# Attention masks moved from a GpSimd addition to the bias tables into a 16-row TensorE product in the score accumulators

### Which function is being tuned?

```python
col_ok = (band_cols[:, None, :] >= win_lo) & (band_cols[:, None, :] < win_lo + NA_WIN_W)
...
bias = rpb[:, row_idx[None, None, :, None], col_idx[:, :, None, :]]
s_loc = jnp.einsum('bhcqd,bhicjd->bhcqij', q_blk, k_band).astype(jnp.float32) + bias
s_loc = jnp.where(col_ok[:, :, None, :], s_loc, -jnp.inf)
s_ctx = jnp.einsum('bhcqd,bhnd->bhcqn', q_blk, kh_c).astype(jnp.float32)
p = jax.nn.softmax(jnp.concatenate([s_loc.reshape(s_loc.shape[:4] + (n_loc,)), s_ctx], -1), axis=-1)
```

### What does the change do?

The first layer's and the second layer's 64 mask additions on GpSimd are gone, and so is the semaphore by which VectorE waited for them; VectorE now waits for the DMA of the bias half itself. A table `per_query` of 16 rows by 128 columns is made of pieces of the identity, once at partition 0 and once at partition 64, by two VectorE copies in each layer: column q holds a one in row q modulo 16. TensorE multiplies it with the first 16 rows of the mask of the band (rows 64 to 79 for the second head) and accumulates the product, 128 queries by 256 local keys, on the local scores of each head: two more products for each pair with local keys.

```diff
         masks = Region(max(r.at, vlat_at + (NT - NCT) * 512))(NBAND, LOC)
+        per_query = Region(ARENA_W - P)(P)
+        assert vlat_at + (NT - NCT) * 512 + NBAND * LOC <= ARENA_W - P
...
                             kb = nk[rows, c, CTX:T].rearrange("p (r w) -> p r w", w=GRID_W)[:, :, BAND_LO[b]:BAND_LO[b] + BAND]
-                            e.matmul(bank[:, 0:LOC], nq[rows, c, at:at + P], kb, start=True, stop=True)
+                            e.matmul(bank[:, 0:LOC], nq[rows, c, at:at + P], kb, start=True, stop=False)
+                        if p == 0:
+                            e.wait_ge(sem("L.masks_loaded"), 16)
+                            e.wait_ge(sem("L.per_query_set"), 2)
+                        for rows, bank in heads:
+                            query = slice(rows.start, rows.start + QB)
+                            e.matmul(bank[:, 0:LOC], per_query[query, :], masks[query, b, :], start=False, stop=True)
...
-                e.wait_ge(sem("L.masks_loaded"), 16)
-                for n in range(2 * NBAND):
-                    e.wait_ge(sem(f"L.bias_loaded{n % 2}"), 16 * (n // 2 + 1))
-                    for q in range(4):
-                        ins = e.tensor_tensor(biasb[:, n % 2, q, :], biasb[:, n % 2, q, :], masks[:, n // 2, :], ALU.add)
-                    ins.then_inc(sem("L.bias_ready"), 1)
                 meet(e, "pool")
...
                 meet(e, "dve")
 
+                for at in (0, DH):
+                    query = slice(at, at + QB)
+                    e.tensor_copy(per_query[query, :].rearrange("p (a b) -> p a b", b=QB),
+                                  ident[query, query].unsqueeze(1).to_broadcast([QB, P // QB, QB])).then_inc(sem("L.per_query_set"), 1)
...
                     if b < NBAND:
-                        e.wait_ge(sem("L.bias_ready"), half + 1)
+                        e.wait_ge(sem(f"L.bias_loaded{half % 2}"), 16 * (half // 2 + 1))
                         local = psum[:, at:at + 2, 0:LOC]
```

### Where does the old version spend its time?

The page is one execution under the profiler, slowest core; times in us unless marked ns, Lnnn a source line. Parts: engine busy times, 40 slices in busy tenths (PEclk is TensorE's granted clock), DMA queues, the critical chain, the costliest instruction groups (busy, mean ns, idle before and its releaser), DMA issues.

```text
span 4508.8 us, 46149 instructions
## 1 busy us (share of the span) xinstructions
PE 3795.1 (84%) x11600; PEld 1777.1 (39%) x11600; DVE 3211.2 (71%) x8355; ACT 805.7 (18%) x2178; POOL 1504.9 (33%) x1425
## 2 busy tenths in 40 slices
PE   7998798888888888888888769988888888888876
PEld 3435554433333333333333335455443333333332
DVE  3106857788878888888888742075888888888885
ACT  2002411211111111111111121033221111111111
POOL 1110104444444444444444410011344444444442
PEclk8998999999999999999999989979999999999999
DMA  7632129999999999999999951123899999999997
GB/s 276 219 115 63 66 112 378 421 410 415 415 414 415 414 411 412 411 408 412 414 413 418 411 229 57 54 78 124 343 421 411 415 413 413 399 418 412 411 415 331
DMA packets 243604, 1486.22 MB, mean 330 GB/s; under 512 B 24961, under 2 KB 49793, under 8 KB 72689
## 3 DMA queue, kind: packets, MB, share of 16 engines
q0 software_dynamic: 191232, 1385.58, 75.1%
q1 hardware_dynamic: 52208, 98.79, 6.4%
HBM read 1477.87 MB, written 2.21 MB: 328 GB/s over the span
## 4 chain that ended last, share of the span: by engine, by line
PE 36%; DMA 26%; DVE 17%; issue 16%; POOL 3%; ACT 1%; DVEq 1%; SPq 0%; POOLq 0%; ACTq 0%; PEldq 0%
DMA arena<-in_updown,arena 25%; PE psum L840 12%; PE psum L812 5%; PE psum L643 4%; PE psum L658 3%; PE psum L782 3%; POOL arena L1181 3%; DVE arena L1572 2%; PE psum L663 2%; DVE arena L1581 2%; DVE arena L1541 1%; DVE arena L1546 1%; PE psum L737 1%; DVE arena L1544 1%; PE psum L591 1%
## 5 line engine op out<-in xcount | busy, mean ns | idle before, releaser
L840 PE MATMUL psum<-arena 128*128 128x512 f32 x5120 | 2426.3, 610 | 523.4 <-DVE arena L1572 522.0
L1181 POOL DMA_INDIRECT arena<-in_updown,arena x1280 | 1416.3, 1106 | 2084.6 <-PE psum L840 1684.5
L1581 DVE CUSTOM_DVE_ANT_0 arena<-arena 128x1024 bf16<-128x1024 f32 x1280 | 1567.6, 1225 | 428.1 <-DMA arena<-in_updown,arena 392.5
L840 PEld LDWEIGHTS psum<-arena 128*128 128x128 f32 x5120 | 906.6, 190 | 1961.7 <-DVE arena L1572 1182.6
L1085 ACT ACTIVATE arena<-arena 128x1 f32<-128x1 f32 x1280 | 258.8, 203 | 2684.5 <-DVE arena L1581 2683.2
L1572 DVE TENSOR_SCALAR arena<-CN,arena 128x128 f32<-128x128 f32 x1280 | 446.5, 349 | 121.5 <-PE psum L840 98.3
L812 PE MATMUL psum<-arena 128*128 (+1 forms) x1280 | 292.8, 382 | 5.6 <-DVE arena L1478 5.6
L812 PEld LDWEIGHTS psum<-arena 128*128 128x128 f32 x1280 | 245.3, 192 | 73.0 <-issue 43.1
L1175 POOL TENSOR_TENSOR arena<-arena 128x256 f32<-128x256 f32 x64 | 48.7, 792 | 602.0 <-DMA arena<-in_bias 602.0
L643 PE MATMUL psum<-arena 128*128 128x512 f32 (+1 forms) x672 | 241.4, 517 | 2.5 <-DMA arena<-in_w_in 2.5
L643 PEld LDWEIGHTS psum<-arena 128*128 128x128 f32 x672 | 128.4, 194 | 120.1 <-issue 108.2
(11 more groups left out here) (195 smaller groups left out, 2564.9 us busy)
## 6 DMA issues: line engine op xcount, KB each, us to landing
arena<-in_ada_w POOLq DMA_DIRECT2D x40, 1024.0 KB, 5.4
arena<-in_updown,arena POOLq DMA_INDIRECT x1280, 12.7
arena<-in_wq SPq DMA_DIRECT2D x16, 1024.0 KB, 18.5
arena<-in_w_in SPq DMA_DIRECT2D x6, 2048.0 KB, 9.6
arena<-in_w_in SPq DMA_DIRECT2D x24, 512.0 KB, 3.9
arena<-in_ada_w SPq DMA_DIRECT2D x4, 2048.0 KB, 14.2
arena<-in_bias SPq DMA_DIRECT2D x16, 512.0 KB, 3.9
arena<-in_w_out SPq DMA_DIRECT2D x2, 4096.0 KB, 12.9
```

Of the source, the lines that this page charges most:

```text
L840: mm = e.matmul(ps[hf][:], diag[:, k % 2, :], ring[k % RING][:, D + hf * 512:D + (hf + 1) * 512], start=False, stop=False, skip_group_chec ...
L1181: e.indirect_dma_start(ring[k % RING], None, updown, bass.IndirectOffsetOnAxis(ap=idx16[:, k:k + 1], axis=0)).then_inc(sem(f"rows{k % RING ...
L1581: e.tensor_tensor_reduce(prod[:, k % 2, :], ring[k % RING][:, 0:D], u, 1.0, 0.0, ALU.mult, ALU.add, dots[:, k:k + 1]).then_inc(sem("L.dot_ ...
```

### What were the times without the change?

| | |
|---|---|
| median of three runs | 4511.37 us (4511.09 to 4517.05) |
| profiled execution: time, span | 4510.56 us, 4508.8 us |
| mean granted TensorE clock | 0.976 |
| PE busy | 3795.1 us (84%) |
| DVE busy | 3211.2 us (71%) |
| ACT busy | 805.7 us (18%) |
| POOL busy | 1504.9 us (33%) |
| of that L1175, the mask additions | 48.7 us, 64 of them, 792 ns each |

### Did it help?

The edit cost 0.52% of the run time.

The changed kernel took 4538.35 us (median of five runs, 4532.85 to 4539.22) against 4511.37 us (also five runs, 4510.03 to 4517.05). The medians lie 27.0 us apart; the ratio over all runs is 1.0052, with an interval of 1.0041 to 1.0063. The change made the kernel slower.

A forecast was written before the change was run, and what follows sets the result against it. In late pairs no engine is full; a loop through VectorE, TensorE and ScalarE sets the pace. Cost of 9.7 us less 9.4 us gain is +0.3, called +1 with the lower clock: 4512 us, range 4503 to 4521.

The forecast's parts named there:

- 0.7 us for products at the lower clock: Whole forecast: a little added for products that meet the lower clock, taking the sum from +0.3 us to +1.
- the scores are inside the loop which paces the late pairs: Later pairs of a layer: VectorE, TensorE and ScalarE form the pacing loop; whatever the scores gain in length, it gains.
- The price of the mask products, 0.54 us for two heads: Scores on TensorE: two added products per pair priced like the local scores, 0.54 us for both heads; 9.7 us in all.
- the 18 pairs that I counted: Of 32 pairs, ten covered by mLSTM work and each layer's first two issued early; 18 left, paying 9.7 us.
- the two heads might not overlap: Mask products: the heads' products take twice as long, 19.4 us against 9.4, giving 4521.5 us; slower had chance 0.12.
- the first two pairs of each layer cost nothing as they are issued early: First two pairs of each layer: issued early, so left out of the 18 pairs that pay for mask products.
- the crowded pairs hide longer scores: First pairs, where VectorE also normalises mLSTM heads: it has no idle time, so longer scores stay hidden; six and four pairs.
- The gain from removing GpSimd's additions, 9.4 us: Attention stages: VectorE runs slower beside GpSimd's additions; removing them gains about 4.7 us per layer, 9.4 us in all.
- 4.4 us of gain: Crowded pairs: part of the gain from removing GpSimd's additions, estimated at 1.1 us each for two halves per layer.

### Why was the prediction wrong?

Main cause: the mask products themselves. With them left out, and everything else of the change in place, the kernel took 4508.76 us, 29.6 us less than with them. In the traces the stretch of scores on TensorE, summed over the 32 pairs with local keys, grew from 40.0 to 72.0 us, 0.84 us a pair at full clock and more at the lower one, and most of it was on the path.

The forecast was 9.7 us of cost less 9.4 us of gain, with 0.7 us for products at the lower clock. Between the traces without and with the mask products the stages differ by 14.2 us in the late pairs (priced at 9.7), 7.7 us in the sums of the last mLSTM head, ahead of which the first two pairs of a layer stand (priced at nothing), 5.5 us in the crowded pairs, where VectorE also normalises the mLSTM heads (priced at nothing), and 3.9 us in the mLSTM stages, which hold no mask product (not priced, the cause open): 31.3 us. The removed additions gave back 4.5 us and not 9.4. That is the 26.8 us by which the stages grew. The failed steps are these terms; two of them, the pairs put at nothing, were a wrong mechanism and not only a wrong size.

- **That the scores are inside the loop which paces the late pairs: right.** The scores of a pair grew from 1.06 to 1.90 us, and the loop from 4.38 to 5.22 us, the same 0.84. The late pairs took 6.3 us longer in the first layer and 6.2 in the second, after what the removed additions gave back there.

- **The price of the mask products, 0.54 us for two heads: too small.** I took it from the distance between two groups that both have 64 rows (the rows of a product are the partitions that it sums over), one of them next to 128-row transposes, and gave the 16-row group the same. For the 18 pairs that I counted this is 15.1 us and not 9.7. The late pairs of three kernels fit a simple sum instead: a group for two heads takes 0.43 us, plus 0.1 us for each neighbour with another number of rows. Transposes have 128 rows, scores 64, the mask products 16, so the changed order 128, 64, 16, 64, 128 has four changes where there were two, each paid once on either side: 0.43 + 2 x 0.2 = 0.83 us. With mask products of 64 rows (zeros in the 48 others) the pair grew by 0.43 us and the kernel took 4521.31 us, 17.0 us less than with 16 rows. With the 16-row products put first, three changes, the pair grew by 0.64 us and the kernel took 4528.31 us, 10.0 us less. The arithmetic in these two kernels is at least that of the changed one. So both added changes together cost about 17 of the 27 us, give or take 4, and leaving out one of them gave back 10. At full clock they are 0.4 us a pair, 13 us in all; the granted clock was higher in several stages of both kernels, so a part of the 17 and the 10 goes with the clock. In the trace it looks like this: the weight load of a group stood idle for 0.33 us, put down to "issue", when the group ahead of it was one of scores or masks with another number of rows (0.17 us behind the transposes), while the load of a group with the same rows ran under the products ahead of it. The Trainium skill, page TensorEngine Tiling (Array Packing), section Key Properties, states that changing the tiling mode drains TensorE, and changing only the tile does not. The trace agrees: the two heads, on different rows but with as many of them, overlap, and the change from 64 to 16 rows costs.

- **That the two heads might not overlap, my way to the slower side, with 4521.5 us: not what happened.** They overlapped. With 64 rows the products of both heads, four instructions of 256 columns, together took 0.43 us, less than the 0.59 us from the start of four transposes of 128 columns to the next group. The measured time lies 17 us above the 4521.5 us, and slower came by the other terms.

- **That the first two pairs of each layer cost nothing as they are issued early: wrong.** Early is not hidden. In TensorE's order they stand right ahead of the sums of the last mLSTM head, and VectorE has nothing else to do until those are there. From the first scores to the first sum it was 1.93 us before and 5.78 us after in the first layer, 3.72 and 6.62 us in the second. Without the mask products of these pairs the kernel took 4530.92 us, 7.4 us less.

- **That the crowded pairs hide longer scores: right in part only.** With 64-row mask products these stages took 36.8 and 26.4 us, against 37.8 and 26.1 us without any: hidden, though at a higher granted clock (0.91 and 0.87 against 0.77 and 0.74). With 16 rows they took 40.3 and 29.1 us. They ran at a granted clock of 0.79 and 0.71, partly at 1.2 GHz (0.83 and 0.78 in the kernel before), and there the scores of a pair took 3.47 us, where it had been 2.01 us at the same clock. VectorE was also not quite without idle time in the kernel before: it waited 0.7 us for the exponential in each layer's crowded stretch, and 4.7 us in the changed kernel. One such wait before:

```profile
484.45 0.16 DVE L1438 RECIPROCAL arena<-arena 128x1 f32<-128x1 f32 x1 [0.67 <-ACT arena L1025]
```

  And the same place in the changed kernel:

```profile
487.80 1.23 PE L709 MATMUL psum<-arena 64*128 64x256 f32 x4
...
488.96 1.22 PE L715 MATMUL psum<-arena 16*128 16x256 f32 x4
...
490.11 1.23 PE L717 MATMUL psum<-arena 64*128 64x256 f32 x4
...
491.27 1.11 PE L745 MATMUL psum<-CN,arena 128*128 128x128 f32 x4
...
493.72 0.16 DVE L1445 RECIPROCAL arena<-arena 128x1 f32<-128x1 f32 x1 [1.63 <-ACT arena L1033]
```

  Transposes of 1.11 us, 0.66 elsewhere, mark the lower clock; at the end VectorE has stood idle for 1.63 us. These stages took 2.0 and 2.5 us longer than before.

- **The gain from removing GpSimd's additions, 9.4 us: the slowing was sized well, its worth was not.** VectorE's busy time in these stages did fall by 10.9 us without them (271.95 to 261.06 us), and a normalisation takes 0.49 us where one beside an addition took 0.99. The Trainium skill, page GPSIMD Engine Reference, section Specifications, states that GpSimd shares its SBUF interfaces with VectorE; the trace agrees. But the stages shortened by only 4.5 us, and the medians of the whole kernel by 3.5 us (4512.29 to 4508.76, with an interval that touches zero). In the late pairs, 3.6 us of VectorE's time brought 1.7 us, as it waits for the exponential anyway. In the crowded pairs, where I had counted 4.4 us of gain, 4.8 us brought 1.0: its waits for the exponential grew in place of the work.

What stays open: the mLSTM stage of the second layer took 2.1 us longer though nothing in it was lengthened, at a lower mean clock (67.6 against 65.5 us, at a granted clock of 0.76 against 0.81). And the part of the span outside these stages, which no edit touches, differed among the traces by up to 8 us (4179.1 to 4187.5 us), so the single terms add up to the time of a kernel only within a few us. Each kernel has one trace, so how much the clock of a stage varies from one execution to the next is not known.

### What carries over to other kernels?

When a small product is put between others on TensorE, price it with its neighbours: count how often the number of rows changes along the order, with a cost for each change read from the trace, and try padding a small contraction with zero rows to the size of its neighbours where that removes a change. Work that is issued early is free only if nothing waits for what stands behind it in the same engine's order. A slowed engine gives back only what it is waited for: take the slowing from its busy time, and the worth from the wait that ends last in each stage.

### What did the runs show of the hardware that I had not expected?

Padding a product from 16 rows to 64, four times the rows, made it faster between groups of 64 rows: 0.63 us to 0.43 us for two heads of 256 columns, and the kernel by 17.0 us. At 1.2 GHz such groups took 0.85 us between equals and 1.15 us between groups of other rows.

The mean clock of one stage with the same products in it differed among the kernels. The mLSTM stage of the second layer, 260 products, by windows of the kernel with 64-row mask products and of that without mask products:

```profile
2934.80:2996.70 61.90, 57.34 (x260) 36.05 (x260) 50.91 (x171) 23.00 (x50) 0.00 (x0) 0.85 0.15 52
```

```profile
2930.60:2995.30 64.70, 60.21 (x260) 38.31 (x260) 50.91 (x171) 23.03 (x51) 0.00 (x0) 0.80 0.15 50
```

The changed kernel's window is 67.60 us at 0.76; with the mask products put first it is 67.70 us at 0.76, without those of the first two pairs 67.60 us at 0.77. Over the five kernels without GpSimd's additions a lower granted clock goes with a longer stage, 5.8 us between the ends, while VectorE's busy time is the same 50.9 to 51.1 us. What sets the place of the low stretches was not tested, and with one trace of each kernel it can be the kernel or the execution.
